# Two more 1 MB weight buffers in a two-layer transformer kernel on eight cores

**Profiler page.** How to read it: one execution, slowest core, us unless ns; L and a number is a source line. 1 busy time by engine, 2 the same in 40 slices (tenths; PEclk the granted TensorE clock), 3 DMA queues, 4 the chain that set the end, 5 groups by cost and what they waited for, 6 DMA issues and landing times.

```text
span 773.4 us, 9388 instructions; the slowest of 8 cores (766.0 to 773.4 us)
## 1 busy us (share of the span) xinstructions
PE 702.5 (91%) x3820; PEld 428.9 (55%) x3820; DVE 345.7 (45%) x651; ACT 233.0 (30%) x416; POOL 189.1 (24%) x93
## 2 busy tenths in 40 slices
PE   1777888999999999999998899999999999999965
PEld 0245567777887465575756565555556756543321
DVE  5789953532786658964234314011402008711000
ACT  0654242332315666662102332011110116611000
POOL 4642700202027994300223222022210000000000
PEclk9888999999999999999999899999999999999999
DMA  7997241122140343008624658758796898999995
GB/s 178 334 299 241 86 143 62 54 73 92 60 143 17 109 150 97 28 1 275 214 76 135 208 201 271 245 200 277 235 327 210 284 311 271 346 327 341 340 319 195
DMA packets 53588, 150.31 MB, mean 194 GB/s; under 512 B 4609, under 2 KB 6305, under 8 KB 53546
## 3 DMA queue, kind: packets, MB, share of 16 engines
q1 hardware_dynamic: 46168, 137.00, 54.0%
q10 hardware_dynamic: 7378, 12.71, 5.1%
HBM read 144.98 MB, written 4.46 MB: 193 GB/s over the span
## 4 chain that ended last, share of the span: by engine, by line
PE 68%; issue 12%; DVE 10%; ACT 4%; DMA 4%; SPq 1%; ACTq 1%; POOL 0%; POOLq 0%; DVEq 0%
PE psum L768 31%; PE psum L1076 9%; PE psum L975 3%; DVE steps L1967 2%; PE psum L1279 2%; PE psum L1019 2%; DMA raw<-in_w_in 2%; DMA sq_scr<-in_k_tri 2%; PE psum L967 2%; PE psum L833 2%; PE psum L951 2%; PE psum L942 1%; PE psum L1259 1%; PE psum L950 1%; DVE AM L2174 1%
## 5 line engine op out<-in xcount | busy, mean ns | idle before, releaser
L675 POOL TENSOR_TENSOR rstd<-stat,neg_half 128x1 f32<-128x1 f32 (+5 forms) x17 | 29.1, 1714 | 376.5 <-DVE stat L2065 222.2
L768 PE MATMUL psum<-w_hi,h_hi 128*128 128x512 f32 (+1 forms) x256 | 103.4, 404 | 0.0
L768 PE MATMUL psum<-w_lo,h_hi 128*128 128x512 f32 (+1 forms) x256 | 99.8, 390 | 0.0
L768 PE MATMUL psum<-w_hi,h_lo 128*128 128x512 f32 (+1 forms) x256 | 99.7, 389 | 0.0
L664 POOL TENSOR_TENSOR w_lo<-raw,w_hi 128x2048 fp32r<-128x2048 f32 x12 | 55.1, 4596 | 155.2 <-DVE w_hi L1896 155.2
L1076 PE MATMUL psum<-raw,h_own 128*64 128x512 f32 x256 | 60.9, 603 | 1.7 <-DMA raw<-in_w_in 1.7
L768 PEld LDWEIGHTS psum<-w_hi,h_hi 128*128 128x128 f32 x256 | 48.5, 189 | 18.6 <-issue 8.8
L689 POOL TENSOR_SCALAR steps<-keys,thr 128x512 bf16<-128x512 f32 x23 | 47.7, 2084 | 41.5 <-PE psum L833 34.3
L1967 DVE TENSOR_SCALAR steps<-keys,thr 128x512 bf16<-128x512 f32 x105 | 53.8, 583 | 0.7 <-PE psum L833 0.7
L768 PEld LDWEIGHTS psum<-w_hi,h_lo 128*128 128x128 f32 x256 | 48.5, 189 | 10.1 <-issue 1.0
L768 PEld LDWEIGHTS psum<-w_lo,h_hi 128*128 128x128 f32 x256 | 48.3, 189 | 9.9
(11 more groups left out here) (457 smaller groups left out, 1243.0 us busy)
## 6 DMA issues: line engine op xcount, KB each, us to landing
raw<-in_w_in SPq DMA_DIRECT2D x50, 1024.0 KB, 7.3
raw<-in_ada_w SPq DMA_DIRECT2D x8, 1024.0 KB, 6.9
raw<-in_w_out SPq DMA_DIRECT2D x5, 1024.0 KB, 6.2
bias_scratch<-bias_out ACTq DMA_DIRECT2D x16, 256.0 KB, 5.7
raw<-in_w_kT SPq DMA_DIRECT2D x4, 1024.0 KB, 8.8
raw<-in_w_sc_proj SPq DMA_DIRECT2D x4, 1024.0 KB, 6.2
slot_v<-in_w_down SPq DMA_DIRECT2D x4, 1024.0 KB, 19.5
bias<-bias_scratch ACTq DMA_DIRECT2D x12, 256.0 KB, 2.9
```

What stands on the lines that cost most here:

```text
L675: pool.tensor_tensor(rstd[:, a:a + n], stat[:, a:a + n], neg_half[:, 0:n], ALU.pow).then_inc(s("rstd_ready"), 1)
L768: last = pe.matmul(out, lhs, rhs, start=(i == 0 and k == 0 and a == 0), stop=(i == c["halves"] - 1 and k == HK - 1 and a == 2))
```

**Starting point.**

| what | value |
| --- | --- |
| time, median of 3 runs | 776.0 us (775.29 to 792.37) |
| profiled execution, its own time | 775.21 us |
| its span on the slowest core (core 4) | 773.4 us |
| spans of the eight cores | 766.0 to 773.4 us |
| TensorE matmul busy | 702.5 us, 91% |
| VectorE / ScalarE / GpSimd busy | 345.7 / 233.0 / 189.1 us |
| moved by DMA | 150.31 MB, mean 194 GB/s |

**Reference program.**

```python
# first block
mod = silu(c) @ ada_w + ada_b
shift, scale, gate = split(mod, 3)
h = rms_norm(x, norm_g) * (1 + scale) + shift
dq, dk, dv, cq, ckv, kr, g = split(h @ w_in)
mixed = concat(differential_attention(dq, dk, dv), latent_attention(cq, ckv, kr))
x = x + gate * ((mixed * silu(g)) @ w_out)
# second block
proj = rmsnorm(x, norm_mix_g) @ w_in_2
merged = (sigmoid(g_ml) * (y_ml @ w_ml_proj) + sigmoid(g_sc) * (y_sc @ w_sc_proj)
          + sigmoid(g_sb) * (y_sb @ w_sb_proj))
x = x + merged @ w_out_2
h2 = rmsnorm(x, norm_mlp_g)
x = x + square(relu(h2 @ w_up)) @ w_down
out = rmsnorm(x, norm_final_g)
```

**Change tried.**

`RAW` goes from 4 to 5, so a fifth permanent 1 MB slot exists from the first fill on (of the first eight fills, five instead of four go there, and three instead of four into the still unused split buffers). One more laid-over slot, `OVER_PE`, covers the positional columns `qpe` and `kpe` from piece 4 on; its first fill waits for the 20 transposes that read them. The gate bias row `gate_b` moves from a place of its own to the start of the first high-part buffer: its load is issued later, in the last first-block chunk, and VectorE writes that buffer again (chunk half 12) only after GpSimd has added the row.

```diff
--- before.py
+++ after.py
@@ -37,7 +37,7 @@
 OWN0 = SEQ - OWN
 HALO = 32
 GRP = 1024
-RAW = 4
+RAW = 5
 SPLIT = 2
 EPS = 1e-6
 
@@ -249,9 +249,9 @@
     rstd_x = at("rstd_x", [P, TT])
     c_act = at("c_act", [P, 8])
     q_gain = at("q_gain", [P, 3])
+    gate_b = at("gate_b", [1, D], F32, w_hi_at)
     pe_at = top[0]
     qpe, kpe = at("qpe", [P, TT, 256]), at("kpe", [P, TT, 256])
-    gate_b = at("gate_b", [1, D])
     S0 = top[0]
     X = at("residual", [P, TT, D])
     S1 = top[0]
@@ -448,6 +448,7 @@
     OVER_UT = slots("uT", S1 + 8192, piece_at["up0"] + 1)
     OVER_K = slots("k", post, piece_at["up0"] + 3, piece_at["up1"])
     W_HI = slots("w_hi", w_hi_at, piece_at["up1"] + 3, piece_at["down0"])
+    OVER_PE = slots("pe", pe_at, N_PIECES)
     OVER_V = slots("v", post + 8192 * 2, piece_at["down0"] + 1, piece_at["down0"] + 2)
 
     BEFORE_H = (*OVER_U, *OVER_UT, *H_END)
@@ -599,6 +600,9 @@
 
                 sp.wait_ge(pieces_used, used_after("gsb" if slot == OVER_OWN[0] else "psc"))
                 sp.wait_ge(s("branch_out"), 1)
+            elif slot in OVER_PE:
+
+                sp.wait_ge(s("trd"), 20)
             elif slot in OVER_D:
 
                 sp.wait_ge(s("ml_stages"), 4)
@@ -1563,7 +1567,6 @@
         act.dma_start(wuq[:, :, :], A["w_uq"].rearrange("(k p) n -> p k n", p=P)).then_inc(late_loaded, 16)
         act.dma_start(wuk[:, :], A["w_uk"]).then_inc(late_loaded, 16)
         act.dma_start(wuv[:, :], A["w_uv"]).then_inc(late_loaded, 16)
-        act.dma_start(gate_b[:, :], A["gate_b"]).then_inc(s("gate_b_loaded"), 16)
         for m in range(EARLY_BIAS, N_BIAS):
             bias_rows(m)
             if m == EARLY_BIAS + 1:
@@ -1614,6 +1617,7 @@
             if c is B[-1]:
                 act.wait_ge(half_done, c["end"] - 1)
                 act.wait_ge(lo_ready, c["end"])
+                act.dma_start(gate_b[:, :], A["gate_b"]).then_inc(s("gate_b_loaded"), 16)
                 for i in range(4):
                     load_bias(i)
             wait_chunk(c)
@@ -1893,6 +1897,9 @@
                 fill = fill_of["half", h]
                 dve.wait_ge(*loaded(fill))
                 dve.wait_ge(half_done, h - SPLIT + 1)
+                if h == B[-1]["end"]:
+
+                    dve.wait_ge(s("pool_set"), 4)
                 dve.tensor_copy(w_hi[h % SPLIT][:, :, 0:w],
                                 slot_buf[fill_slot[fill]][:, 0:HK * w].rearrange("p (k n) -> p k n", k=HK)).then_inc(hi_ready, 1)
                 hi_n[0] += 1
```

**Effect.** The kernel needs nearly the same time, 0.45% less.

The change took the time from 776.0 to 771.8 us (medians); the ratio is 0.9955, 95% interval 0.9938 to 0.9973, so the kernel became 2.1 to 4.8 us faster. Some executions of every kernel here run several per cent longer at a lower granted clock, and the ratios leave those out. The profiled execution after took 771.8 us; its spans go from 764.5 to 770.0 us, on average 767.7 us against 769.5 us before.

The account below looks back on a forecast made before the run. The prediction took the weight stream to set the end from 660 us on, with TensorE busy nearly throughout before. Sum: 776.0 - 4.0 (stream pause) - 1.7 (TensorE wait) = 770.3 us, 8 in 10 between 767.0 and 774.3.

Parts of the forecast that it names:

- larger term: Weight stream behind the two fills at 632.93 us: 4 us to be gained of some 5 us of pause.
- What bounds the kernel: TensorE is busy nearly throughout up to about 640 us; from 660 us on the weight stream sets the end.
- the event stays: At 632.93 us two stick-breaking projection fills wait for a tensor, not a free buffer, and still hold up all behind.
- The gain behind the event: Behind the two fills at 632.93 us the stream's pause shrinks, as more slots are free: 4 us of some 5.
- the pause: Some 5 us without streaming behind 632.93 us, mostly where the next fill waited until 641.03 us for a buffer.
- three fills find a slot at once: Behind 632.93 us, the fill that waited until 641.03 us and two behind it find a slot free at once.
- The 1.7 us ahead of the event: Ahead of the two held fills, TensorE's one 1.7 us wait for a fill vanishes and they go out earlier.
- The gate bias: Moving it costs nothing: GpSimd has added it at 294.85 us, VectorE writes over it at 301.83 us.
- The feared crowding of the first 60 us: Strongest opposite case: more prefetch crowds small transfers and full queues, TensorE starts later, the stream's gain is eaten: 778 us.
- stream term: The 4 us forecast from filling the weight stream's pause behind the two fills at 632.93 us.

**Why the forecast sum was near and its larger term was not.**

The main cause of the measured gain, 0.45% (0.27 to 0.62%) at first and 0.35% on a second chip: two more buffers let weight fills go out earlier at two places, and each gives a part. With the buffers used only for the last 38 fills, the kernel was 1.9 us faster than before (ratio 0.9976, 0.9964 to 0.9989); with the buffers used only before those, 1.2 us (0.9985, 0.9973 to 0.9997); with both, 2.7 us (0.9965). The two places are parted by the event: at about 628 us SyncE issues two fills that had to wait for a tensor under their slots, and all fills behind them in the list had to wait too.

- **What bounds the kernel was read rightly.** The forecast said that from 660 us on the weight stream sets the end. When every laid-over slot but the new one came into use two pieces later in the list, two pieces (2.1 MB) fewer were left behind the event. With no work of TensorE removed, the kernel took 770.33 us where the change took 775.58 on the same chip: 5.3 us less, close to the 2 x 3.1 us that two pieces take at 335 GB/s.
- **That the event stays, as two fills there wait for a tensor and not for a buffer, was right,** and such waits limit the change. An earlier one holds the list until about 600 us, and by then two slots stand free: in the kernel just named they were filled at 595.5 and 597.2 us, ahead of a fill that waited for its tensor until 603.0 us. That is where its 5.3 us come from.
- **The gain behind the event was oversized: 4 us forecast, 1.9 us measured (0.9 to 2.8)** with the buffers used only there. The term that was mis-sized is the pause: the stream's 131.6 us less 126.5 us, for 42.4 MB at 335 GB/s, was taken as some 5 us of pause, 4 of them to be gained. The stream stood idle for less, on average 4.2 us in the first 120 us behind the event, and only 2.4 us of these, 5 to 30 us behind it, were the pause for a buffer. Another 1.1 us fell in the first 5 us, where the stream starts from an empty queue, and 0.6 us came later; neither went away. After the change the idle was 1.9 us, 0.3 of it from 5 to 30 us. The rows before hold a check on this: the next fill came 8.1 us after the first two, and two pieces at 3.1 us each take 6.2 us of that, which leaves about 1.9 us (an estimate).
- **The idle that went away did not all come back as time.** Between the kernel with the buffers used only ahead of the event and the change, both on the second chip, idle fell by 2.5 us and the stream by 0.8 us in one profile of each; the mean span of a core over all counted runs fell by 1.4 us. The forecast took 335 GB/s as a rate of the core's own. While a core's neighbour paused, the core ran at 375 and 420 GB/s in two such windows, against about 345 with both streaming, so a pause of one core is in part used by the other.
- **That three fills find a slot at once was one third right.** One did, 0.93 us behind the event. The next waits for the tensor that its slot lies over, and left 9.12 us behind the event before and after alike. It cost little, as three pieces were under way by then, 9.3 us at 3.1 us each.
- **The 1.7 us ahead of the event was about right: 1.2 us measured (0.2 to 2.1)** with the buffers used only there. The forecast took the slowest core's one wait of TensorE for a fill; four of the eight cores had such waits, of 0.7 to 1.7 us in all. The stretch from about 472 to 600 us took 127.1 to 129.3 us before, 127.91 us on average, and 127.13 or 127.14 us on every core after. A mean core gains 0.8 us there and the worst 2.1.
- **The gate bias shows no cost, as said:** GpSimd has added it at 294.04 us and VectorE writes over it at 301.01 us. No run moves it alone.
- **The feared crowding of the first 60 us did not show up in the time.** GpSimd's first mask, which waits for the first block's last projection, starts at 236.8 us before and 237.2 us after on average, and at about 472 us the mean core is where it was (471.67 and 471.66 us).

So the time fell into the stated range (771.8 us, where 770.3 was forecast) with a stream term that was twice too large. The gain was forecast at 5.7 us and came out at 2.1 to 4.8 us, and on the second chip at 2.7; the range of 767.0 to 774.3 us was wide enough to hold both, which is luck for that term.

What stays open: where the difference between 2.5 us of idle and 0.8 to 1.4 us of time went. That the neighbour's faster flow took it is argued from rates that rise and fall against each other; no kernel here let one core stream alone, as all eight run one program. Open too is why one core of a pair comes later than the other: over all counted runs on the second chip, neighbours' spans differ by 4.6 us on average before and by 2.9 us with the change, so the slowest core gained 3.0 us there and the mean core 2.2.

**What to carry to other kernels.**

In this list, issued in order, the buffers helped only between two fills that wait for something other than a buffer. So when slots are added, look at moving the places of those held fills down the list by as many; here that was worth twice the buffers themselves. And size a filled pause by the gap between two fills less the time that the pieces already under way take, here 8.1 less 6.2 us, not by what the whole stream is short of an ideal rate. Even of that, when all cores fill their pauses together, less comes back than the idle time: here 0.8 to 1.4 of 2.5 us.

**What the runs showed of the hardware that was not expected.**

Cores 0 and 1, 2 and 3, 4 and 5, 6 and 7 seem to share a flow of weights. Among cores that pass the event within 2.5 us of each other, neighbours' rates behind it move against each other (correlation -0.32 on average over 8 pairs in six profiles), and those of other cores together (0.43 over 91 pairs). In 2 us windows from 630 to 662 us in which a core's own DMA share was at least 0.97, it got 399 GB/s on average while its neighbour was under 150 GB/s (42 windows). With the neighbour at 250 GB/s or more it got 349 GB/s while some other core was under 150 (28 windows), and 332 GB/s while none was (425 windows). The Trainium skill, in "HBM Reference", section Specifications (TRN2), says that the two cores of a domain share its bandwidth, that one streaming alone reaches about 425 GB/s and each of two about 358. The 399 GB/s lie some 6% under the first figure, and the 332 GB/s some 7% under the second.
